# Turning the rotary halves with GpSimd copies, and cutting the first loads into quarters

**Trace summary.** How to read it: one execution, slowest core, us unless ns; L and a number is a source line. 1 busy time by engine, 2 the same in 40 slices (tenths; PEclk the granted TensorE clock), 3 DMA queues, 4 the chain that set the end, 5 groups by cost and what they waited for, 6 DMA issues and landing times. The chain is left out here.

```text
span 2294.8 us, 35176 instructions
## 1 busy us (share of the span) xinstructions
PE 2200.2 (96%) x14573; PEld 1505.2 (66%) x14573; DVE 924.5 (40%) x1975; ACT 383.5 (17%) x864; POOL 437.9 (19%) x366
## 2 busy tenths in 40 slices
PE   8999999999999998998999999999999999989998
PEld 7888899986799987887633333333333333358887
DVE  3242465745444564626333333332333323344232
ACT  1210220024101023225200000000000000022331
POOL 0120598820088850022000000000000000000000
PEclk9999999999999999999999999999999999999999
DMA  6344744465854454333699999999999999972412
GB/s 265 131 139 139 253 168 157 160 235 198 317 201 167 165 183 157 129 112 126 263 417 426 429 428 427 428 428 428 410 427 428 428 428 428 428 298 97 184 65 101
DMA packets 61444, 619.38 MB, mean 270 GB/s; under 512 B 6832, under 2 KB 8112, under 8 KB 12592
## 3 DMA queue, kind: packets, MB, share of 16 engines
q1 hardware_dynamic: 59904, 612.13, 67.0%
q10 hardware_dynamic: 1424, 5.58, 0.7%
HBM read 616.63 MB, written 1.05 MB: 269 GB/s over the span
## 5 line engine op out<-in xcount | busy, mean ns | idle before, releaser
L2968 PE MATMUL ps<-expert_ring,moe_xg 128*64 128x512 f32 x1280 | 281.8, 593 | 9.9 <-DMA expert_ring<-we_dram 9.7
L3014 PE MATMUL ps<-expert_ring,mix_y 128*64 128x512 f32 x1024 | 228.5, 596 | 11.2 <-DMA expert_ring<-we_dram 11.2
L2968 PEld LDWEIGHTS ps<-expert_ring,moe_xg 128*64 128x64 f32 x1280 | 90.6, 137 | 189.7 <-issue 168.0
L470 PE MATMUL ps<-x_res,ring 128*128 128x256 f32 x896 | 201.4, 384 | 9.0 <-DMA x_res<-x_dram 9.0
L470 PEld LDWEIGHTS ps<-x_res,ring 128*128 128x128 f32 x896 | 170.3, 193 | 34.4 <-DMA ring<-w_in_dram 9.0
L3280 DVE TENSOR_SCALAR mix_y<-ps 128x512 f32<-128x512 f32 x32 | 22.1, 692 | 421.5 <-PE ps L2968 421.5
L2785 POOL COPY unscaled_x<-modulations 128x8 f32<-128x8 f32 x1 | 0.2, 198 | 933.8 <-POOLq L3069 933.8
L2968 PE MATMUL ps<-ring,moe_xg 128*64 128x512 f32 x768 | 168.2, 593 | 0.5 <-DVE moe_xg L2929 0.3
L3014 PEld LDWEIGHTS ps<-expert_ring,mix_y 128*64 128x64 f32 x1024 | 69.9, 137 | 147.5 <-issue 127.0
L628 POOL TENSOR_TENSOR seven_weights<-ring 128x512 f32<-128x512 f32 (+1 forms) x72 | 94.0, 1306 | 323.4 <-DVE seven_x_turned L644 286.5
L3182 ACT ACTIVATE mix_y<-mix_y 128x512 f32<-128x512 f32 x32 | 20.1, 630 | 740.0 <-DVE mix_y L3280 740.0
(11 more groups left out here) (633 smaller groups left out, 3325.2 us busy)
## 6 DMA issues: line engine op xcount, KB each, us to landing
expert_ring<-we_dram SPq DMA_DIRECT2D x144, 2048.0 KB, 22.6
ring<-we_dram SPq DMA_DIRECT2D x47, 2048.0 KB, 25.5
ring<-w_in_dram SPq DMA_DIRECT2D x55, 1024.0 KB, 4.9
ring<-ffn_up_dram SPq DMA_DIRECT2D x44, 1024.0 KB, 5.0
ring<-ada_dram SPq DMA_DIRECT2D x36, 1024.0 KB, 4.9
ring<-w_out_dram SPq DMA_DIRECT2D x16, 1024.0 KB, 5.0
ring<-ffn_dn_dram SPq DMA_DIRECT2D x16, 1024.0 KB, 5.0
ring<-ple_g_dram SPq DMA_DIRECT2D x8, 1024.0 KB, 5.9
```

Of the source, the lines that this page charges most:

```text
L470: mm = pe.matmul(core.ps[:, bank_of[n, c], 0:TOK], held, moved, start=(k0 + k == 0), stop=(k0 + k == kt[panel] - 1))
L2968: mm = pe.matmul(ps[out, bank, :], xg[:, j % 4, j // 4, :], w[:, bank * D + at:bank * D + at + 512], start=False, stop=(j == 7))
L3014: mm = pe.matmul(ps[out, 2, :], hidt[:, at_k:at_k + S], w[:, i * D + at:i * D + at + 512], start=False, stop=(k == DT - 1))
```

**Timings so far.**

| what | value |
|---|---|
| time, median of 3 runs | 2299.25 us (2298.65 to 2299.47) |
| the profiled execution: its own time, its span | 2296.64 us, 2294.8 us |
| TensorE matmuls busy | 2200.2 us, 96% |
| VectorE busy | 924.5 us, 40% |
| GpSimd busy | 437.9 us, 19% |
| ScalarE busy | 383.5 us, 17% |
| DMA, mean | 270 GB/s, 619.38 MB |

**Reference program.**

```python
def apply_rope(t, positions):
    half = t.shape[-1] // 2
    inv_freq = ROPE_THETA ** (-jnp.arange(half, dtype=jnp.float32) / half)
    ang = positions.astype(jnp.float32)[:, :, None, None] * inv_freq
    cos, sin = jnp.cos(ang), jnp.sin(ang)
    tf = t.astype(jnp.float32)
    t1, t2 = tf[..., :half], tf[..., half:]
    return jnp.concatenate([t1 * cos - t2 * sin, t2 * cos + t1 * sin], axis=-1).astype(t.dtype)
...
        q_pe = apply_rope(q_pe, positions)                  # third block, 8 heads, 32 wide
        k_pe = apply_rope(k_rope[:, :, None, :], positions) # one key part for all 8 heads, 32 wide
...
        qm = apply_rope(q_mb.reshape(B, S, MOBA_HEADS, MOBA_HEAD_DIM), positions)  # 8 heads, 64 wide
        km = apply_rope(k_mb.reshape(B, S, MOBA_HEADS, MOBA_HEAD_DIM), positions)
...
    proj = x @ w_in                                         # first product of the first block
    dt_raw = proj[..., o2:o3]                               # its 16 step columns
```

**Change tried.** The 17 matmuls by a constant matrix go, and with them the two matrices. GpSimd copies each half to the place of the other into a scratch tile in SBUF, 32 partitions at a time: two copies for each of the 9 tiles of the first attention, four for each of the 8 tiles of the second, with four scratch tiles in turn. The sign moves into the sines. For this the rotary columns of two weight arrays are laid out anew, with their halves 32 partitions apart. VectorE reads the copy in place of PSUM, for the first attention on 64 partitions alone. The 8 key copies stand between the swaps on GpSimd.

At the start the first panel and the input are each asked for in four parts, and TensorE waits for one part of each before every second slice of the first tile. The vectors come before the step weights, the step product moves from tile 0 to tile 3, the matrices are asked for after the first tile and the embedding input after tile 12.

```diff
 SLOT = KG * PANEL
+START_PARTS = 4
+PER_PART = KG // START_PARTS
 ALPHA = (2 * DEPTH) ** 0.25
...
-    def rotation(width):
-
-        half = width // 2
-        low = c % width < half
-        return np.where(low, -1.0 * (r == c + half), 1.0 * (r == c - half))
-
-    m["rot64"] = rotation(64)
-
-    rotated = (c >= 64) & (c < 96)
-    m["rot32"] = rotation(32) * rotated
     rel = r + P - c2
...
     m["col_e"] = r % N_EXPERTS
-    m["invf64"] = np.float32(10000.0) ** (-(np.arange(P) % 32).astype(np.float32) / np.float32(32))[:, None]
-    m["invf32"] = np.float32(10000.0) ** (-(np.arange(P) % 16).astype(np.float32) / np.float32(16))[:, None] * rotated.T
+    at = np.arange(P)
+    low64, low32 = np.where(at % 64 < 32, -1.0, 1.0), np.where(at % 64 < 32, -1.0, 1.0)
+    m["invf64"] = (np.float32(10000.0) ** (-(at % 32).astype(np.float32) / np.float32(32)) * low64)[:, None]
+    m["invf32"] = (np.float32(10000.0) ** (-(at % 16).astype(np.float32) / np.float32(16)) * low32 * (at >= 64))[:, None]
     m["halves"] = np.concatenate([r < HD, r >= HD], axis=1)
...
         self.turn, self.lead = 0, FIRST_SLOT
+        self.in_parts = True
...
     slot = core.slot_of(i)
-    pe.wait_ge(core.panel_loaded[slot].sem, core.panel_loaded[slot].at(16 * (i // RING + 1)))
+    if not core.in_parts:
+        pe.wait_ge(core.panel_loaded[slot].sem, core.panel_loaded[slot].at(16 * (i // RING + 1)))
     core.turn += 1
...
         w = core.a[name][j, :, k0 * PANEL:(k0 + kn) * PANEL]
-        sp.dma_start(core.ring[:, slot, 0:kn * PANEL], w).then_inc(core.panel_loaded[slot].sem, 16)
+        if core.in_parts and i == 0:
+            wide = PER_PART * PANEL
+            for n in range(START_PARTS):
+                loaded = core.first_parts[n] if n < START_PARTS - 1 else core.panel_loaded[slot]
+                sp.dma_start(core.ring[:, slot, n * wide:n * wide + wide], w[:, n * wide:n * wide + wide]).then_inc(loaded.sem, 16)
+        else:
+            sp.dma_start(core.ring[:, slot, 0:kn * PANEL], w).then_inc(core.panel_loaded[slot].sem, 16)
         core.issued += 1
...
-    def __init__(self, sig):
-        self.sig = sig
+    def __init__(self, core, x_parts):
+        self.core, self.x_parts = core, x_parts
     def wait(self, pe, k):
-        if k == 0:
-            pe.wait_ge(self.sig.sem, self.sig.at(16))
+        core = self.core
+        if k % PER_PART == 0:
+            n = k // PER_PART
+            panel_part = core.first_parts[n] if n < START_PARTS - 1 else core.panel_loaded[core.slot_of(0)]
+            pe.wait_ge(panel_part.sem, panel_part.at(16))
+            pe.wait_ge(self.x_parts[n].sem, self.x_parts[n].at(16))
+            core.in_parts = n < START_PARTS - 1
...
-    x_loaded, dtw_loaded, vec_loaded, mat_loaded = core.sem_f, core.sem_g, core.sem_h, core.const_loaded
+    dtw_loaded, vec_loaded, mat_loaded = core.sem_g, core.sem_h, core.const_loaded
+    x_parts = [core.counter(f"x_part{n}") for n in range(START_PARTS)]
     dt_summed, cond_cleared = core.shared[26:28]
...
     def loads(act):
-        act.dma_start(core.x[:, :, :], core.a["x"]).then_inc(x_loaded.sem, 16)
+        for n, part in enumerate(x_parts):
+            ks = slice(n * PER_PART, n * PER_PART + PER_PART)
+            act.dma_start(core.x[:, ks, :], core.a["x"][:, ks, :]).then_inc(part.sem, 16)
+        act.dma_start(core.vec[:, :], core.a["vectors"]).then_inc(vec_loaded.sem, 16)
         act.dma_start(dtw[:, :, :], core.a["w_dt"]).then_inc(dtw_loaded.sem, 16)
-        act.dma_start(core.vec[:, :], core.a["vectors"]).then_inc(vec_loaded.sem, 16)
-        act.dma_start(core.mat[:, :], core.a["matrices"]).then_inc(mat_loaded.sem, 16)
         act.wait_ge(vec_loaded.sem, vec_loaded.at(16))
...
     def step_sums(pe):
+        yield 3
         pe.wait_ge(dtw_loaded.sem, dtw_loaded.at(16))
...
         yield 1
+        act.dma_start(core.mat[:, :], core.a["matrices"]).then_inc(mat_loaded.sem, 16)
+        yield 4
         link = core.link("act", act)
...
             loads(act)
+
+        def embedding_loads(act):
+            yield 12
             act.dma_start(run.p_in[:, :, :, :], core.a["p"].rearrange("l p t n -> p l t n")).then_inc(run.p_loaded.sem, 16)
...
         linear(core, parts, None, tiles, head=head, act_work=more_loads, pool_work=clear, banks=3,
-               source=Loaded(core.sem_f), seven=seven, by_rows=("ffn_up0", "ple_g0", "ffn_up1", "ple_g1"),
+               source=Loaded(core, x_parts), seven=seven, by_rows=("ffn_up0", "ple_g0", "ffn_up1", "ple_g1"),
                weave=Weave((*pe_ssd, *(n.tensor for n in norms), window.tensor, modulation_rest, *(f[0] for f in finishes), leading.tensor),
-                           (*act_ssd, *(n.scalar for n in norms), parts_of_bias.scalar, window.scalar, leading.scalar),
+                           (*act_ssd, embedding_loads, *(n.scalar for n in norms), parts_of_bias.scalar, window.scalar, leading.scalar),
                            (*dve_ssd, *(n.vector for n in norms), *turns, parts_of_bias.vector, window.vector, *(f[1] for f in finishes), leading.vector),
...
 ROPE_BANK, SCORE_AT, TURN_AT = 3, 4, 6
-MLA_ROPES, MB_ROPES = 9, 8
+MLA_ROPES, MB_ROPES, ROPE_PARTS = 9, 8, 4
...
-    def turned(i):
-        return "rot32" if i < MLA_ROPES else "rot64"
-
     def sine(i):
...
-    def bank(i):
-        return ROPE_BANK if i % 2 == 0 or i >= MLA_ROPES else 7
-
-    def rotations(pe):
-        for i, t in enumerate(tiles):
-            yield rope_slot[i]
-            if i == MLA_ROPES:
-                wait(pe, "v_copied", 2)
-            if i == MLA_ROPES + 4:
-                wait(pe, "v_copied", 4)
-            if i >= 2:
-                wait(pe, "taken", i if i >= MLA_ROPES else i - 1)
-            pe.wait_ge(core.act_evac.sem, core.act_evac.at(source[i]))
-            pe.matmul(ps[:, bank(i), 0:TOK], core.m(turned(i)), t, start=True, stop=True).then_inc(*inc("swapped"))
+    def copies(i):
+        return 2 if i < MLA_ROPES else 4
+
+    def copied_by(i):
+        return sum(copies(n) for n in range(i + 1))
+
+    def rows_of(i):
+        return slice(64, P) if i < MLA_ROPES else slice(0, P)
...
                 pe.wait_ge(core.act_evac.sem, core.act_evac.at(b3.V0 + 4))
-                wait(pe, "taken", MLA_ROPES)
             else:
                 pe.wait_ge(core.act_evac.sem, core.act_evac.at(b3.MV0 + 4))
-                wait(pe, "taken", MLA_ROPES + 4)
             if n >= 1:
...
             sin, cos = sine(i)
-            wait(dve, "swapped", i + 1)
-            dve.tensor_tensor(part[:, i % 2, :], ps[:, bank(i), 0:TOK], sin, ALU.mult).then_inc(*inc("taken"))
-            link(dve.tensor_tensor(t, t, cos, ALU.mult))
+            rows = rows_of(i)
+            other, own = part[rows, i % ROPE_PARTS, :], t[rows, :]
+            wait(dve, "swapped", copied_by(i))
+            dve.tensor_tensor(other, other, sin[rows, :], ALU.mult).then_inc(*inc("taken"))
+            link(dve.tensor_tensor(own, own, cos[rows, :], ALU.mult))
             wait(dve, "taken", i + 1)
-            dve.tensor_tensor(t, t, part[:, i % 2, :], ALU.add).then_inc(*inc("roped"))
+            dve.tensor_tensor(own, own, other, ALU.add).then_inc(*inc("roped"))
...
-        wait(pool, "roped", 1)
-        for t in range(DT):
+        def swap(i):
+            pool.wait_ge(core.act_evac.sem, core.act_evac.at(source[i]))
+            if i >= ROPE_PARTS:
+                wait(pool, "roped", i - ROPE_PARTS + 1)
+            if i == MLA_ROPES:
+                wait(pool, "keyed", 4)
+            if i == MLA_ROPES + 4:
+                wait(pool, "keyed", DT)
+            n = copies(i)
+            for q in range(4 - n, 4):
+                to, of = slice(32 * q, 32 * q + 32), slice(32 * (q ^ 1), 32 * (q ^ 1) + 32)
+                if i > 0 or q > 4 - n:
+
+                    wait(pool, "swapped", copied_by(i) - 4 + q)
+                pool.tensor_copy(part[to, i % ROPE_PARTS, :], tiles[i][of, :]).then_inc(*inc("swapped"))
+
+        def key(t):
             pool.wait_ge(core.act_evac.sem, core.act_evac.at(b3.K0[t] + 1))
-            pool.tensor_copy(kv[64:96, t, :], lat[64:96, 3, :]).then_inc(*inc("keyed"))
+            if t == 0:
+                wait(pool, "roped", 1)
+            wait(pool, "swapped", copied_by(MLA_ROPES - 1 if t < 4 else MLA_ROPES + 3))
+            pool.tensor_copy(kv[64:P, t, :], lat[64:P, 3, :]).then_inc(*inc("keyed"))
+        for i in range(MLA_ROPES):
+            swap(i)
+        for t in range(4):
+            key(t)
+        for i in range(MLA_ROPES, MLA_ROPES + 4):
+            swap(i)
+        for t in range(4, DT):
+            key(t)
+        for i in range(MLA_ROPES + 4, MLA_ROPES + MB_ROPES):
+            swap(i)
         yield
...
     def close():
-        for name, n in zip(names, (1, 1, 1, 1, 1, 3, 1, 1, MLA_ROPES + MB_ROPES, MLA_ROPES + MB_ROPES, MLA_ROPES + MB_ROPES, DT, 4, 4, 1)):
```

(26 more changed lines are left out.)

**Outcome.** The edit saved 0.5% of the run time.

The kernel after takes 2287.31 us (median of 4 runs, 2286.57 to 2289.05), against 2298.95 us for the kernel before in the same session (2298.51 to 2299.47). The ratio is 0.995 with a 95% interval of 0.9938 to 0.9962: 11.6 us less, and by the interval between 8.7 and 14.3 us. The profiled execution took 2286.71 us, with a span of 2285.1 us; that is 9.7 us less than the span before.

What follows compares the result with a forecast made beforehand. It took TensorE to bound the kernel both at the start and in the second attention's rotations. From 2299.25 us it took 4 for the start and 6.5 for the rotations, giving 2288.7 us, range 2285.3 to 2293.3.

Steps and rivals of the forecast that it cites:

- TensorE bounds both places: Start and second attention's rotations: TensorE has nothing to do until about 9 us, then is busy 20.00 of 20 us.
- 34 entries at 0.213 us are 7.2 us: Rotations: 16 + 16 + 2 = 34 entries leave TensorE, at 0.213 us each, 7.2 us less.
- 0.7 us of it come back as longer waits: Rotations: 0.7 us taken off the gain, as a wait on key copies or the attention's chain may grow.
- GpSimd is idle enough and runs ahead: Rotations: GpSimd, busy only 1.04 us in that stretch, takes 50 short copies; four scratch tiles let it run ahead.
- The first matmul starts at 5 us: Start: first quarters of panel and input, 0.5 MB, moved by about 4 us; with latency, first matmul at 5 us.
- The later quarters follow every 1.3 us and the data stays ahead of TensorE: Start: later quarters land every 1.3 us, while TensorE takes 1.7 us for a quarter's four entries.
- The first pass (the eight matmuls of the first tile) takes as long as before, at 0.425 us an entry: Start: first matmuls go at 0.425 us an entry, so the pass starts and ends about 4 us earlier.
- 4 us at the start, and they last: Start: 4 us less, which should last since expert loads are released by work that starts earlier too.
- The term for the rotations: Rotations in the sum: 6.5 us less, from 7.2 us of TensorE entries with 0.7 us taken off.
- The later request for step weights, matrices and embedding input: Start: the matrices come later, but their first users come after several tiles; no time was put on it.

**Why the prediction was right, and where a step of it was off.**

It said 2288.7 us (2285.3 to 2293.3), faster by more than 0.2% with a chance of 0.91. Measured were 2287.31 us, 0.5% less.

The main cause of the 11.6 us: 17 float32 matmuls of 128x128x256 left a TensorE that is busy for all but 1.51 of the 201.7 us of that block, and each entry was worth its pace. In the third block it has 34 trace entries less, and the stretch from the block's first sums to its last spreading fell from 201.7 to 194.4 us. With only the rotary part of the change the kernel took 2291.33 us against 2299.2, 7.9 less. With 17 unused matmuls put back into the kernel after it took 2295.01 us, 7.7 more than without, and the stretch was 201.7 us again. The second cause is the start: with its part of the change alone the kernel took 2296.40 us, 2.8 less (1.6 to 6.0), and the kernel with the 17 unused matmuls, which has the new start and TensorE's old work, took 4.2 less than the kernel before (2.1 to 6.4).

Step by step:

- *TensorE bounds both places.* Right. It was busy for all but 1.51 of 201.7 us in the third block before, and it stood for 9 us at the start.
- *34 entries at 0.213 us are 7.2 us.* Right: 7.30 us. An entry's own duration in the trace, 379 ns, would have given 34 x 0.379 = 12.9 us; entries overlap, and the pace is what counts.
- *0.7 us of it come back as longer waits.* Off. Nothing came back: TensorE's idle time in the block stayed at 1.51 us, and its one wait for a key copy at 1.5 us. That wait ends with ScalarE's delivery of the key tile and a 0.4 us copy, and ScalarE in turn waits for TensorE, so the wait moved along with TensorE. None of TensorE's other waits in the block grew either. This term should have been zero.
- *GpSimd is idle enough and runs ahead.* Right. The 50 copies take about 0.4 us each, and GpSimd waited before them for tiles from ScalarE and for free scratch tiles.
- *The first matmul starts at 5 us.* Right, 5.34 us in the profile after and 4.86 to 5.03 in the three other executions with quarters, that is, with the first panel and the input each asked for in four parts.
- *The later quarters follow every 1.3 us and the data stays ahead of TensorE.* Wrong, most of all for the fourth quarter. TensorE began its weight loads for the four quarters at 5.31, 7.22, 8.86 and 11.12 us, so 1.9, 1.6 and 2.3 us apart; the first three kept up only because TensorE itself took 1.7 us for a quarter. The fourth came at 11.1 us, later than the whole input before (9.0), and at 10.8 and 10.6 in two other executions with the same start. Panels asked for right behind the quarters shared the engines with it: with these held back it came at 9.6 us, and the first pass was over at 11.15 us, against 11.5 to 12.1 in the three others. Why it still came later than the whole input is open.
- *The first pass (the eight matmuls of the first tile) takes as long as before, at 0.425 us an entry.* It did take as long, 6.7 us, but by luck, from two things that cancelled. The first 8 entries went at that pace; from 8.9 us on the other 8 went at about 0.22 us an entry, which saved what the wait for the fourth quarter cost. Busy time by stretch in the kernel after (TensorE matmuls, TensorE weight loads, VectorE, ScalarE, GpSimd, granted clock, DMA share, GB/s):

```profile
5.30:8.90 3.60, 3.56 (x8) 2.39 (x9) 0.00 (x0) 0.00 (x0) 0.00 (x0) 1.00 1.05 383
8.90:11.10 2.20, 1.09 (x5) 0.64 (x4) 0.00 (x0) 0.00 (x0) 0.00 (x0) 1.00 1.03 424
11.10:12.10 1.00, 0.95 (x5) 0.88 (x6) 0.00 (x0) 0.00 (x0) 0.00 (x0) 1.00 1.01 412
```

  TensorE goes through 8 entries in 3.56 us at first, then through 5 in 1.09. The granted-clock column reads 1.00 throughout and doesn't show this first rise; the pace does. The Trainium skill says in "TensorE: Matmul & The Clock Gate", Part 1, that the throttled clock is the default and activity releases it; the trace agrees: the pace doubled at 8.9 us here, with TensorE at work since 5.3, and only at 15.1 us in the kernel before, where it had been at work since 9.0. With the old start in another execution (the rotary part alone) it doubled at 12.9 us, with TensorE at work since 8.5, and the pass took 5.8 us. With the quarters it doubled at 8.9, 9.9, 10.0 and 11.2 us in four executions. So part of the lead in any one trace is the moment of this rise.
- *4 us at the start, and they last.* About right in size, and mostly lasting. In time the start gave 2.8 us alone and 4.2 in the kernel with the unused matmuls, with 4 inside both intervals. The lead in the traces was smaller: 3.6 us by the end of the first pass, 3.5 at 64 us, 2.3 when the third block begins, and with the start alone 3.6, then 2.1. Of the 1.2 us between 64 us and the third block 0.5 were lost at a wait for a panel at 579 us, which the kernel before had in time, and 0.7 in the stage that waits for expert loads. The lead need not be their cause. With the rotary part alone, so without a new start, TensorE waited 0.6 us for that panel and 21.2 us in all for expert loads (20.9 before, 21.4 after), and with the start alone 20.4.

The gain was 11.6 us where the sum had 10.5. The term for the rotations was 0.8 us too small (6.5 against 7.3). For the start the traces say 0.4 to 1.7 us less than the 4 of the forecast, and the times 1.2 less to 0.2 more, so the runs do not say on which side that term missed.

The later request for step weights, matrices and embedding input, which the prediction priced at nothing, was worth nothing by itself: with the first panel and input loaded whole but those requests kept late, the kernel took 2292.10 us, against 2291.33 with the old start. What it is worth beside the quarters was not run.

**What to carry to other kernels.**

When an engine is busy without a gap over a stretch, work taken off it is worth its pace, the busy stretch divided by its count, and not the duration of one entry. It pays in full if the engine that takes the work over waits for its inputs anyway and has scratch tiles to run ahead. Cut only the first load that the bounding engine stands for into pieces, and look at what is queued behind it: panels that are not needed yet share the engines with the last pieces. A lead won at the start has to be read again further on, where loads and not the engine set the pace, and in more than one execution.

**What the runs showed of the hardware that I had not expected.**

**Queues share the DMA engines by packets, not by bytes.** From 9 to 12 us in the kernel after, panels in pieces of 8 KB are on SyncE's queue (q1), and on ScalarE's (q10) the last 2 KB pieces of the input and then the vectors, in pieces under 2 KB (packets, MB):

```profile
q1 hardware_dynamic: 144, 1.05, 83.1%
q10 hardware_dynamic: 143, 0.23, 20.1%
```

The Trainium skill says in "DMA: Bandwidth & Descriptors", Queues, rings and completion order, that each engine takes turns between its queues packet by packet; the trace agrees with its 144 to 143. The bytes are 1.05 MB against 0.23. So a load cut finer loses ground to a coarse one beside it. The quarters with the panels held back moved, together with the vectors and step weights behind them, at a mean of 239 GB/s over the first 10 us (the quarters were done at 9.6), whole loads at 317.

**TensorE's granted clock falls to its lower level a few times in each execution, in part at places that change.** Three stretches in the kernel after; 0.50 is 1.2 GHz and 1.00 is 2.4. In the second, at the lower level, and in the third TensorE is busy all the time, but just before the fall (the first) it was busy for only 3.40 of 5.20 us. In the kernel before, too, the fall at 827 us came behind a stretch with idle time, 5.28 us busy of the 7.50 before it:

```profile
577.00:582.20 5.20, 3.40 (x47) 1.87 (x48) 0.43 (x1) 0.00 (x0) 0.00 (x0) 1.00 1.01 421
582.20:585.60 3.40, 3.40 (x10) 2.65 (x9) 0.00 (x0) 0.00 (x0) 0.00 (x0) 0.50 1.01 424
600.00:603.40 3.40, 3.40 (x18) 2.99 (x17) 0.84 (x2) 0.00 (x0) 0.00 (x0) 1.00 0.56 227
```

That is 10 entries against 18 in the same time. In the kernel before the drop at 582 us is missing and there is one at about 827 us, where this kernel has none (over 823 to 831 us the mean is 0.79 before and 1.00 after). All seven traces have one at 885 to 895 us. The drops at 582 and 827 us moved the lead by 1.6 us each. The profiled execution with whole loads had more of them, 20.5 us in all ahead of the last instructions against 13.7 in the kernels before and after, and took 2295.72 us where the median of that kernel was 2292.10. Differences of one or two microseconds between two traces of kernels like this one can't be put down to a change; the length of a stretch with a granted clock of 1.00 throughout, like the third block here, repeats to 0.1 us (194.3 or 194.4 us in the four kernels without the matmuls, 201.6 or 201.7 in the three with them).

**VectorE's instructions became less regular.** With the sine product now read from SBUF, its 17 instructions took 414 to 630 ns, where those that read PSUM took 416 to 426. Whether that comes from where it reads, or from GpSimd's copies running beside it, was not tested. It was of no account for the time: TensorE's idle time in the third block stayed at 1.51 us.
